# Products without a reader on TensorE in the convolution, the delta rule's preamble and the head of each step

## The diff under test

A helper issues products of the matrix of ones with 512 columns of constants into a PSUM bank; nothing reads what it writes. It is called with 14 products at the start of TensorE's program in the convolution and in the delta rule, and in each step with one product after the row spreading and five after the products of keys and queries.

```diff
+def keep_warm(p, bank, n):
+
+    for _ in range(n):
+        p.nc.tensor.matmul(bank, p.ones, p.cons[:, 0:512], start=True, stop=True)
+
+
 def conv(p):
...
         @block.tensor
         def _(pe):
+            keep_warm(p, ps[7], 14)
             for t in range(NT):
...
         @block.tensor
         def _(pe):
+            keep_warm(p, ps[1], 14)
             pe.wait_ge(sem("g_ready"), 1)
...
                     mm.then_inc(sem(f"rows{d}"), 1)
+                keep_warm(p, ps[1], 1)
                 for d in range(2):
                     B = ps[4 * d:4 * d + 4]
                     pe.wait_ge(sem(f"kqT{d}"), 2 * s + 2)
...
                     mm.then_inc(sem(f"kk{d}"), 1)
+                keep_warm(p, ps[1], 5)
                 for d in range(2):
                     pe.wait_ge(sem(f"x{d}"), X_STEPS * s + 1)
```

## The computation

```python
qkv = silu(short_conv(proj[..., C_QKV:C_G], conv_c))
qc = l2_norm(qkv[..., :W_QK_C]) * DK_C ** -0.5
kc = l2_norm(qkv[..., W_QK_C:2 * W_QK_C])
g_f = -exp(a_log_f) * softplus(pf[..., 2 * H_C:3 * H_C] + dt_bias_f)   # g_b likewise

# gated_delta_chunked(q, k, v, beta, g, s0)
gc = cumsum(g)
lower = eye + beta * (k @ k.T) * dec_strict
u  = solve(lower, beta * v)
wk = solve(lower, beta * exp(gc) * k)
qk = (q @ k.T) * dec_incl
# per chunk:
w = u - wk @ state
o = q_dec @ state + qk @ w
state = g_last * state + k_dec.T @ w
```

## The kernel as it stood

| what | value |
|---|---|
| median of 3 runs | 5673.27 us (5671.37 to 5678.05) |
| the profiled execution's own time | 5679.52 us |
| its span | 5677.7 us |
| TensorE busy (matmul) | 4520.4 us, 80% |
| VectorE busy | 3352.6 us, 59% |
| ScalarE busy | 1386.1 us, 24% |
| GpSimd busy | 2913.8 us, 51% |
| mean granted TensorE clock | 0.934 |

### Its profile

One profiled execution on the slowest core, in us unless ns is written; L12 is line 12 of the kernel. 1 busy time (PEld: TensorE's weight loads), 2 busy tenths in 40 slices (PEclk: granted clock), 3 DMA queues, 4 the chain that ended last, 5 costly groups with the idle time before them and its releaser, 6 DMA issues. The chain is left out here.

```text
span 5677.7 us, 51105 instructions
## 1 busy us (share of the span) xinstructions
PE 4520.4 (80%) x15092; PEld 2314.5 (41%) x15092; DVE 3352.6 (59%) x8542; ACT 1386.1 (24%) x3530; POOL 2913.8 (51%) x2690
## 2 busy tenths in 40 slices
PE   8788898877778778777697888888887787787775
PEld 3588664433323223222245885643333232232222
DVE  5555475656566666666455555656666666666664
ACT  1211452222222222222112115422222222222221
POOL 0022001777777777777601220017777777777775
PEclk9888898999999999999998888999999999999998
DMA  6100003999999999999860000049999999999998
GB/s 236 37 3 1 15 1 126 396 375 364 378 362 374 370 368 363 367 368 362 328 235 8 3 1 15 13 151 394 380 370 369 368 370 365 364 367 364 371 364 304
DMA packets 425563, 1471.60 MB, mean 259 GB/s; under 512 B 46528, under 2 KB 52288, under 8 KB 424768
## 3 DMA queue, kind: packets, MB, share of 16 engines
q0 software_dynamic: 368640, 1342.34, 62.3%
q1 hardware_dynamic: 56640, 125.89, 6.3%
HBM read 1464.49 MB, written 3.57 MB: 259 GB/s over the span
## 5 line engine op out<-in xcount | busy, mean ns | idle before, releaser
L1525 PE MATMUL psall<-ring,diag 128*128 128x512 f32 x5120 | 2556.3, 636 | 872.6 <-DMA ring<-in_peer_v,eidx 423.0
L1337 DVE CUSTOM_DVE_ANT_0 ring<-ring,mixed 128x1024 f32<-128x1024 f32 x1280 | 1565.3, 1223 | 1044.3 <-DMA ring<-in_peer_u,eidx 843.4
L1525 PEld LDWEIGHTS psall<-ring,diag 128*128 128x128 f32 x5120 | 945.6, 199 | 2439.4 <-issue 1429.6
L1256 POOL DMA_INDIRECT ring<-in_peer_u,eidx x1280 | 1316.0, 1028 | 1138.0 <-DVE eidx L1194 748.4
L1256 POOL DMA_INDIRECT ring<-in_peer_v,eidx x1280 | 1421.1, 1110 | 560.7 <-issue 316.0
L1422 ACT ACTIVATE act<-dot 128x2 f32<-128x2 f32 x640 | 129.6, 202 | 2195.6 <-DVE dot L1337 1129.5
L1414 ACT ACTIVATE diag<-cons,wgt 128x128 f32<-128x128 f32 x1280 | 442.5, 393 | 314.2 <-issue 120.1
L464 POOL TENSOR_TENSOR mlt<-lt,lmask 128x512 f32<-128x512 f32 x120 | 174.6, 1465 | 474.3 <-DVE lt L550 336.4
L1481 PE MATMUL psall<-h2T,wq 128*128 128x128 f32 (+1 forms) x1024 | 288.0, 436 | 7.8 <-issue 5.4
L456 POOL MEMSET state<- 64x512 f32 x2 | 1.0, 517 | 501.8 <-POOLq L375 501.8
L1481 PEld LDWEIGHTS psall<-h2T,wq 128*128 128x128 f32 x1024 | 159.3, 193 | 139.3 <-issue 137.6
(11 more groups left out here) (285 smaller groups left out, 4863.7 us busy)
## 6 DMA issues: line engine op xcount, KB each, us to landing
mixed<-in_w_mod SPq DMA_DIRECT2D x32, 1024.0 KB, 5.3
wq<-in_w_pq SPq DMA_DIRECT2D x64, 512.0 KB
ring<-in_peer_u,eidx POOLq DMA_INDIRECT x1280
ring<-in_peer_v,eidx POOLq DMA_INDIRECT x1280
wring<-in_w_mod SPq DMA_DIRECT2D x8, 2048.0 KB, 14.0
wring<-in_w_in_tm SPq DMA_DIRECT2D x4, 2048.0 KB, 12.4
ring<-in_w_out SPq DMA_DIRECT2D x4, 2048.0 KB, 11.8
wring<-in_w_in_fm SPq DMA_DIRECT2D x2, 2048.0 KB, 8.5
```

What stands on the lines that cost most here:

```text
L1256: nc.gpsimd.indirect_dma_start(out=ring[:, n % slots, :], out_offset=None, in_=d[table], in_offset=bass.IndirectOffsetOnAxis(ap=p.eidx[:, ...
L1337: nc.vector.tensor_tensor_reduce(out=p.u[:, n % UR, :], in0=p.u[:, n % UR, :], in1=p.mixed[:, t, :], scale=1.0, scalar=0.0, op0=ALU.mult, ...
L1525: mm = nc.tensor.matmul(bank, p.diag[:, n % VR, :], p.v[:, n % VR, 512 * c:512 * c + 512], start=(s == 0), stop=(s == UNIT - 1))
```

## Measured

New time over old: 1.0121, so slower.

The changed kernel takes 5744.76 us (median of 6 runs, 5739.78 to 5752.37) against 5675.69 us before (6 runs): a ratio of 1.0121, 95% interval 1.0108 to 1.0134, so about 69 us slower. The profiled execution is a quick one of its kind, 5727.64 us with a span of 5725.8 us; its span is 48 us over the one of before, so the trace holds 48 of the 69 us. Its mean granted clock is no lower than before (0.942 against 0.934 in the two traces), and yet it is slower.

A forecast was written before the change was run, and what follows sets the result against it. The prediction took the stages' chain of waits as the bound, with VectorE leading in the steps up to level 2. It summed +8 us for the single product and -4 us for convolution and preamble to +4: 5677 us, range 5667 to 5686.

The forecast's parts named there:

- The step that failed: In each step, five products after the key products sit in TensorE's wait and keep its clock up; gain zero.
- The single product: Before the key products in each of ten steps: no wait to fill, VectorE's chain begins some 0.8 us later, +8 us.
- Convolution and preamble: Fourteen products at each start: 0.4 us won per layer in the first, 1.5 in the second, about 4 over two layers.
- the strongest way to the other side: Preamble warm in both layers (-8 us with convolution), about 1 us won in the steps where TensorE leads; about 5661 us.
- its 1 us: In the steps, the single product keeps the clock up, so about 1 us is won where TensorE leads.

## Afterwards

### Why the prediction was wrong

The forecast was 5677 us, within 5667 to 5686; measured were 5744.76 us.

**The main cause.** The five products after the key products moved a stretch of half clock from a place where TensorE had slack to one where it leads. Before, the clock fell while TensorE waited for the first XT (the transposed inverse, which VectorE makes), and level 1 of the doubling ran partly at 1.2 GHz; that cost nothing, since VectorE was busy from one operation to the next until level 2. With the five, level 1 runs at the full clock, TensorE is done sooner, and VectorE is not: the wait before level 2 grows from 1.4 us or less to 3.2 us in every step, the clock falls in it or just behind it, and level 2, in which everything waits for TensorE, runs at half speed. From level 2 to the products behind level 6 it is 31.13 us in every step before, and 34.3 to 37.3 us after; over the ten steps of the trace that is 54.3 us more. The number that shows the cause: with the change kept whole and three more products of the same sort put into that wait, this stretch is back at 31.13 us in all ten steps, the products of keys with the state in level 2 went back from a median of 417 ns to 272, and the kernel took 5677.35 us, a ratio of 1.0000 (0.9987 to 1.0013) to the kernel before.

**The step that failed.** The forecast said that the five "keep its clock up, but that buys nothing", since level 2 waits for VectorE, and put them at zero. That holds for the products ahead of the wait: they were faster and VectorE did lead. What was left out is what a faster TensorE does next: it waits longer, and the wait has a cost of its own in the clock. The forecast read from one step that level 2 waits 1.18 us for VectorE, and didn't ask how long the wait would be once level 1 was quicker. With the five in each step and the fourteen at the start of the convolution and of the delta rule, without the single product, the kernel took 5729.67 us; with the fourteens alone 5675.97: 54 us for the fives.

**The single product.** It was said to have no wait to sit in, and to start VectorE's chain 0.8 us later in each of ten steps, 8 us. The mechanism was right: VectorE's wait for the key products went from 0.29 to 1.16 us, 0.87 us. The kernel with the fourteens and the single one took 5687.44 us, 11.5 us over that with the fourteens alone, and its steps are 1.27 us longer in the trace (67.91 against 66.64). The rest over 0.87 us lies in the head of the step too: from the first copy of keys to VectorE's first use of the key products it is 6.9 us on average where it is 5.4 with the fourteens alone. In the fourth step the second tile's keys are transposed in 1.06 us there, against 0.60 with the fourteens alone, so more of the head runs at half clock; why stays open. Against the full change, leaving the single one out saved 15 us.

**Convolution and preamble.** The forecast counted 4 us over two layers, as it expected the clock to fall among the four-column products. It stayed up for most of them: 2.48 us against 4.43, and the traces of all kernels with the fourteens show 2.7 to 4.0 us a layer won from the start of the convolution to the first copy of keys. By the traces the term was too small by 2 to 3 us, close to what the forecast had named as the strongest way to the other side (8 us). The timed runs don't show the gain. The 5661 us of that other way don't quite come out of its terms: 8 us off, 8 us on for the single product and, if its 1 us is meant for each of ten steps, 10 us off give 5663 us.

**The sum.** Over the kernel with the fourteens alone, the fives cost 54 us and the single product 11.5 us, each measured without the other: 65 us. Both together cost 69 us (5744.76 against 5675.97 us), and the change against the kernel before the same 69 us.

The Trainium skill's page "TensorE: Matmul & The Clock Gate", section "HAM oscillation — how this bites in real kernels", describes a kernel whose products fall to the lower clock at every wait for a DMA, so that the next group starts slow each time. The traces here agree for a wait for VectorE: 1.97 us for products that take 1.10, behind a wait of 3.22 us.

### What to carry to other kernels

In this kernel, products that only keep the clock up won time in the traces where the real work right behind them is on the path (the running sums: 2.48 us against 4.43); where another wait lay ahead, they shifted the idle time, and the fall of the clock with it, to that wait. So follow the engine past the place that you fill: which wait grows, and who leads behind it. The mean clock says nothing on the time: with three more products in the wait it was 0.951, and the kernel took as long as before at 0.934 (both in the trace). Look at the clock in the stretch where TensorE leads.

### What the runs showed that was not expected

The kernel became 1.2% slower at a mean clock that did not fall: the median is 0.9375 over its eight runs and 0.936 over 25 of the kernel before. The half clock also reaches over more than the first products: in the first step the level-2 group took from 287.98 to 301.93 us until VectorE had both directions' results, 13.95 us, where it had taken 8.09 (289.40 to 297.49). And in the runs with the fives the clock did not always fall inside the wait: without the single product the eight instructions that ended the wait in the first step still took 1.13 us, and the ones behind them 1.97 us, so TensorE was already at work again when it was slowed. In the changed kernel two of the ten steps were slowed only behind the first sixteen instructions, and these two lost 3.2 us where the others lost 5.8 to 6.2.
